# Attention heads in pipeline, two alternating h buffers, and the next unit's front moved ahead of the feed-forward: a hybrid encoder layer on eight cores

## The chip, the cores and the metric

The kernel runs on all 8 cores of one Trainium2 chip. A core has five engines with a queue each: TensorE (PE; its weight loads are shown as PEld), VectorE (DVE), ScalarE (ACT), GpSimd (POOL) and SyncE (SP, which issues the DMAs here). The metric is device microseconds of the slowest core. No data goes between the cores.

## What is computed

One layer of a streaming encoder over two prompt sequences of 8192 frames and 16 short sample sequences of 16 frames. Cut to what matters here:

```
h = rmsnorm(x, g_pre1); z = h @ w_in       # 512 S5 input | 256 pooling input | 256 queries
y_ssm  = glu(gelu(s5_scan(u_ssm)))         # complex diagonal state space, 32 groups x 64 states
y_pool = multiscale_pool(u_pool)           # trailing means over 2/4/8/16 frames, then a linear
y_mem  = memory_attention(q_mem, mk, mv)   # 4 heads of 64 over 256 memory tokens, softmax
gates  = sigmoid(h @ w_gate + b_gate)      # 3 x 1024
merged = gates0*(y_ssm @ w_br_ssm) + gates1*(y_pool @ w_br_pool) + gates2*(y_mem @ w_br_mem)
x  = x + rmsnorm(merged @ w_out, g_post1)
h2 = rmsnorm(x, g_pre2)
a, g = split(h2 @ w_ffn_up)                # 2 x 2816
f  = (gelu(causal_conv3(a) + b_dw) * g) @ w_ffn_down
x  = x + rmsnorm(f, g_post2)
```

Outputs are x for both groups, the memory keys and values, and the last states of S5, pooling and convolution.

## The kernel before

A quarter of one prompt sequence (2048 frames) and two sample sequences belong to each core. The kernel keeps activations transposed (features on partitions) and goes through the frames in units of up to 256: 24 *prefix* units over the frames ahead of the core's own, of which only the S5 state is kept (`front`, then `prefix_wsum`); 8 *main* units of 256 frames; and a last unit of 40 frames with three segments (8 prompt frames and the two samples). `drive` (L922) writes the order:

- `front(d)` (L866): `norm_stats` of x (L579: eight squares on ScalarE into two buffers, eight matmuls with a matrix of ones into one PSUM tile, then scale, square root and reciprocal into `rstd`), `make_h` (L588: eight VectorE operations into `hT`), the two tiles of `w_in`, `pooling`, and `s5_front` (L605). That one transposes, multiplies by `Qm`, evicts into `Sall` and ends with the chain over the states: for a main unit 32 steps of five `tensor_tensor` operations on POOL, each step on the result of the last (L639 to L650). A prefix unit has no chain.
- `back_a(d)` (L901): loads x of the next unit, then `attention`, `merge_branch` 1 and 2 (gates into `gT` on ScalarE, products on VectorE), `s5_back` (L668, which copies `Sall` to `Sbf` on ScalarE first, and so needs the finished chain), `merge_branch` 0, `merge_out` (L789: eight output tiles, evicted to `m2T` on ScalarE, then `resid_norm`, L799: norm of `m2T`, 16 VectorE operations that add it to x), and `ffn_up` (L807).
- `ffn_up` has its own `norm_stats` and `make_h`, again into `hT`, and then 22 tiles j of 16 matmuls each. For each tile ScalarE evicts a into `abuf`, POOL copies two columns of history in and out (L831, L834) and starts the convolution (L839), VectorE does its other two steps (L840, L841), ScalarE the GELU and VectorE the product with g out of PSUM (`stage_b`, one tile late) into `actT`.
- `back_b(d)` (L915): `ffn_down` (L847: eight tiles of 22 matmuls over all of `actT`, evicted to `m2T`), `resid_norm`, store.

For each main unit j the order is `back_a(j)`, `front(j+1)`, `back_b(j)`. So the next unit's front stands between up-projection and down-projection.

Each engine runs its queue in the order in which the Python wrote it; the class `Rec` (L66) adds the semaphore waits from read and written names. One name stands for a whole tile: a reader of `actT` or `hT` waits for the last write to it. Five PSUM banks `pm` rotate through all products (`pmR`, L268). Each weight tile comes by DMA into one of three slots (`wsl`); `wget` (L569) issues the loads up to two tiles ahead, in the order of use, which is found by running `drive` once in advance. x is in one of two buffers by the parity of the unit.

In `attention` (L734) each head does its two score matmuls, two exponentials on ScalarE, then two matmuls with the values and two with ones (for the denominators), then reciprocal and product on VectorE. Heads follow one another:

```python
for h in range(4):
    ...
    mm(p_[:, 0:sn], KT[...], qT[...], True, True, ["KT", "qT"], [pk])
    act(t_[:, 0:sn], p_[:, 0:sn], AF.Exp, [pk], [tk], scale=0.125)
    ...
    mm(po_[0:64, 0:sn], Vb[...], pts[mc][0][:, 0:sn], mc == 0, mc == 1, ...)
    mm(pd_[0:64, 0:sn], onesb[:, 0:64], pts[mc][0][:, 0:sn], mc == 0, mc == 1, ...)
```

Of the kernel before, what the change touches and what calls it, by code (L numbers as in the profile page):

```python
# [10 lines left out]
ALU = mybir.AluOpType  # L11
# [142 lines left out]
def build(M, dbg=False):  # L154
# [127 lines left out]
    P_GP1 = o; o += 8  # L282
# [296 lines left out]
    def norm_stats(src, srck, n):  # L579
# [5 lines left out]
        act(rstd[:, 0:n], rstd[:, 0:n], AF.Sqrt, ["rstd"], ["rstd"])  # L585
        E("dve", ["rstd"], ["rstd"], lambda e, n=n: e.reciprocal(out=rstd[:, 0:n], in_=rstd[:, 0:n]))  # L586

    def make_h(src, srck, n, gi):  # L588
        for kc in range(8):
            gcol = prm[:, P_GV + gi * 8 + kc:P_GV + gi * 8 + kc + 1]  # L590
            stt("dve", hT[:, kc, 0:n], src[:, kc, 0:n], gcol, rstd[:, 0:n], ALU.mult, ALU.mult, [srck, "rstd", "prm"], ["hT"])

    def proj(wt, wk, kcs, colsel, rhs_fn, rhs_keys, n, part=128):
        p_, pk = pmR.next()
# [137 lines left out]
            ts("dve", ypT[:, tl, 0:n], p_[:, 0:n], prm[:, P_PSC + tl:P_PSC + tl + 1], None, ALU.mult, None, [pk, "prm"], ["ypT"])  # L732

    def attention(segs, n):  # L734
        for sg in segs:
            c0, sn, kv = sg["c0"], sg["n"], sg["kv"]
            for h in range(4):
                hq, r0 = h // 2, (h % 2) * 64
                pts = []
                for mc in range(2):  # L740
                    p_, pk = pmR.next()
                    mm(p_[:, 0:sn], KT[r0:r0 + 64, kv, hq, mc * 128:(mc + 1) * 128], qT[r0:r0 + 64, hq, c0:c0 + sn], True, True,
                       ["KT", "qT"], [pk])
                    t_, tk = PTR.next()
                    act(t_[:, 0:sn], p_[:, 0:sn], AF.Exp, [pk], [tk], scale=0.125)
                    pts.append((t_, tk))
                po_, pok = pmR.next()
                pd_, pdk = pmR.next()
                for mc in range(2):
                    mm(po_[0:64, 0:sn], Vb[:, kv, mc, h * 64:(h + 1) * 64], pts[mc][0][:, 0:sn], mc == 0, mc == 1,  # L750
                       ["Vb", pts[mc][1]], [pok])
                for mc in range(2):
                    mm(pd_[0:64, 0:sn], onesb[:, 0:64], pts[mc][0][:, 0:sn], mc == 0, mc == 1, ["onesb", pts[mc][1]], [pdk])
                E("dve", [pdk], ["rden"], lambda e, pd_=pd_, sn=sn: e.reciprocal(out=rden[:, 0:sn], in_=pd_[0:64, 0:sn]))  # L754
                tt("dve", ymT[:, h, c0:c0 + sn], po_[0:64, 0:sn], rden[:, 0:sn], ALU.mult, [pok, "rden"], ["ymT"])

    def merge_branch(b, role, n):
        brdefs = {
            0: (["brs0", "brs1"], 4, 512, 128, lambda kc: yss[:, kc, 0:n], ["yss"]),
            1: (["brp"], 2, 1024, 128, lambda kc: ypT[:, kc, 0:n], ["ypT"]),  # L760
            2: (["brm"], 4, 1024, 64, lambda kc: ymT[:, kc, 0:n], ["ymT"]),
        }
        brn, kcn, bcols, bp, rfn, rkeys = brdefs[b]
        for hf in range(2):
            gwt, gwk = wget(f"gate{b}{hf}")
            gv = wview(gwt, 8, 512)
            for o4 in range(4):
                ot = hf * 4 + o4
                pg, pgk = proj(gv, gwk, range(8), slice(o4 * 128, (o4 + 1) * 128), lambda kc: hT[:, kc, 0:n], ["hT"], n)
                act(gT[:, ot, 0:n], pg[:, 0:n], AF.Sigmoid, [pgk, "prm"], ["gT"],  # L770
                    bias=prm[:, P_BGATE + b * 8 + ot:P_BGATE + b * 8 + ot + 1])
        for bi, nm in enumerate(brn):
            bwt, bwk = wget(nm)
            bv = wview(bwt, kcn, bcols, bp)
            ots = range(bi * 4, bi * 4 + 4) if len(brn) == 2 else range(8)
            for ot in ots:
                csel = slice((ot % 4) * 128, (ot % 4 + 1) * 128) if len(brn) == 2 else slice(ot * 128, (ot + 1) * 128)
                pb, pbk = proj(bv, bwk, range(kcn), csel, rfn, rkeys, n)
                if role == "first":
                    tt("dve", m2T[:, ot, 0:n], pb[:, 0:n], gT[:, ot, 0:n], ALU.mult, [pbk, "gT"], ["m2T"])  # L780
                else:
                    f_, fk = tfR.next()
                    tt("dve", f_[:, 0:n], pb[:, 0:n], gT[:, ot, 0:n], ALU.mult, [pbk, "gT"], [fk])
                    if role == "mid":
                        tt("dve", m2T[:, ot, 0:n], m2T[:, ot, 0:n], f_[:, 0:n], ALU.add, ["m2T", fk], ["m2T"])
                    else:
                        tt("dve", mgT[:, ot, 0:n], m2T[:, ot, 0:n], f_[:, 0:n], ALU.add, ["m2T", fk], ["mgT"])

    def merge_out(n, xb, xk):  # L789
        for hf in range(2):  # L790
            wt_, wk_ = wget(f"out{hf}")
            wv = wview(wt_, 8, 512)
            for o4 in range(4):
                ot = hf * 4 + o4
                p_, pk = proj(wv, wk_, range(8), slice(o4 * 128, (o4 + 1) * 128), lambda kc: mgT[:, kc, 0:n], ["mgT"], n)
                cp("act", m2T[:, ot, 0:n], p_[:, 0:n], [pk], ["m2T"])
        resid_norm(n, P_GP1, xb, xk)

    def resid_norm(n, gofs, xb, xk):  # L799
        norm_stats(m2T, "m2T", n)  # L800
# [6 lines left out]
    def ffn_up(segs, n, first_main, xb, xk):  # L807
        norm_stats(xb, xk, n)
        make_h(xb, xk, n, 1)
        pend = []  # L810

        def stage_b(j, pg, pgk, cb, cbk):
# [6 lines left out]
        for q in range(11):  # L819
            wt_, wk_ = wget(f"up{q}")  # L820
            wv = wview(wt_, 8, 512)
            for jj in range(2):
                j = 2 * q + jj
                pa, pak = proj(wv, wk_, range(8), slice(jj * 128, (jj + 1) * 128), lambda kc: hT[:, kc, 0:n], ["hT"], n)
                pg, pgk = proj(wv, wk_, range(8), slice(256 + jj * 128, 256 + (jj + 1) * 128), lambda kc: hT[:, kc, 0:n], ["hT"], n)
# [40 lines left out]
    def front(d, nxt=None, part="all"):  # L866
        kind, segs, n = d["kind"], d["segs"], d["n"]
        xb, xk = xbufs[d["par"]]
        if part in ("all", "A1"):
            load_x(d)  # L870
            if nxt is not None and kind == "prefix":
                load_x(nxt)
            norm_stats(xb, xk, n)
            make_h(xb, xk, n, 0)
            if part == "A1":
                return
        wt_, wk_ = wget("in0")
        wv = wview(wt_, 8, 512)
        for ot in range(4):
            p_, pk = proj(wv, wk_, range(8), slice(ot * 128, (ot + 1) * 128), lambda kc: hT[:, kc, 0:n], ["hT"], n)  # L880
            cp("act", zs[:, ot, 0:n], p_[:, 0:n], [pk], ["zs"])
        if kind != "prefix" or d["last_prefix"]:
            wt_, wk_ = wget("in1")
            wv = wview(wt_, 8, 512)
            for ot in range(4):
                if kind == "prefix" and ot >= 2:
                    break
                p_, pk = proj(wv, wk_, range(8), slice(ot * 128, (ot + 1) * 128), lambda kc: hT[:, kc, 0:n], ["hT"], n)
# [9 lines left out]
            sg = segs[0]  # L898
            cp("pool", phist[:, :, 0, :], up[:, :, sg["po"] + n - HP:sg["po"] + n], ["up"], ["phist"])

    def back_a(d, nxt=None):  # L901
        segs, n = d["segs"], d["n"]
        xb, xk = xbufs[d["par"]]
        if nxt is not None:
            load_x(nxt)
        attention(segs, n)
# [2 lines left out]
        wg_, wgk_ = wget("glu")  # L909
        s5_back(segs, n, wg_, wgk_)  # L910
        merge_branch(0, "last", n)
        merge_out(n, xb, xk)
        ffn_up(segs, n, d["first_main"], xb, xk)

    def back_b(d):  # L915
# [6 lines left out]
    def drive(descs):  # L922
# [254 lines left out]
```

How the kernel before makes its waits and increments, by code:

```python
            def body(eng):  # L1019
                for it in stream:
                    if it[0] == "w":
                        eng.wait_ge(sems[it[1]], it[2])
                    else:
                        ins = it[1](eng)
                        ins.then_inc(sems[it[2]], it[3])
```

## Time and profile before

| what | value |
|---|---|
| time, median of 3 runs | 3301.47 us (3299.19 to 3305.28) |
| time of the profiled execution | 3301.39 us |
| its span (slowest core, core 5) | 3300.0 us |
| spans of the 8 cores | 3283.7 to 3300.0 us |
| TensorE busy | 1807.0 us (55%) in 16066 matmuls |
| VectorE busy | 1449.5 us (44%) |
| ScalarE busy | 960.6 us (29%) |
| GpSimd busy | 681.0 us (21%) |
| chain that ended last | PE 41%, DVE 24%, ACT 12%, issue 11%, POOL 5%, DMA 5% |

The shares are means over setup, prefix units and main units. A prediction about a change to the main units needs the stretches of one of them: below, one unit is cut at the points where its work changes, and its engines' queues are followed in order of time. In the rows of the timeline the columns are start, duration, engine, line, operation, output and inputs, count, and in brackets how long the engine sat idle before it and who ended that. Several instructions in a row can be merged into one row. L331 is the helper that records every matmul, L299, L307, L311, L315, L319 and L327 are those of the other operations.

### The profile page before, as it was taken

The numbers are of one execution on the slowest core, as the hardware profiler recorded it, in microseconds if no ns is written. First come the engines' busy times: TensorE is split into PE (matmuls) and PEld (weight loads), VectorE is DVE, ScalarE is ACT, GpSimd is POOL, SyncE is SP. The second block draws the span as 40 slices with busy tenths as digits, with TensorE's granted clock in tenths as the row PEclk, the third lists the DMA queues.
The fourth block names the chain that finished last, engine by engine and source line by source line (L and its number), as shares of the span: only waits on it lengthen the run. The fifth ranks groups of instructions, "written<-read, shape, count | busy, mean of one in ns | idle before, by whom it ended". The sixth has DMA issues, their size and how long they took to land.

```text
span 3300.0 us, 52796 instructions; the slowest of 8 cores (3283.7 to 3300.0 us)
## 1 busy us (share of the span) xinstructions
PE 1807.0 (55%) x16066; PEld 1353.7 (41%) x16066; DVE 1449.5 (44%) x2761; ACT 960.6 (29%) x2215; POOL 681.0 (21%) x2374
## 2 busy tenths in 40 slices
PE   0121345545555456675676676675675676676542
PEld 0121234334333334454554554554554454454442
DVE  3764256656655624334434334334244244245321
ACT  0000244344344223233233233232233233233232
POOL 2003400000000051240241241231331332322103
PEclk9999666656656667777877878778777777778655
DMA  9997222212222224353344444344434343344344
GB/s 111 110 109 122 96 65 77 77 52 77 77 56 73 58 71 127 111 165 119 133 152 140 127 142 147 124 140 152 129 130 152 129 152 138 114 143 151 118 165 159
DMA packets 101749, 387.12 MB, mean 117 GB/s; under 512 B 14144, under 2 KB 55744, under 8 KB 71872
## 3 DMA queue, kind: packets, MB, share of 16 engines
q1 hardware_dynamic: 98640, 351.77, 33.5%
q0 software_dynamic: 2832, 31.98, 8.6%
q8 instruction: 134, 2.20, 0.3%
q14 instruction: 143, 1.17, 0.1%
HBM read 406.47 MB, written 41.22 MB: 136 GB/s over the span
## 4 chain that ended last, share of the span: by engine, by line
PE 41%; DVE 24%; ACT 12%; issue 11%; POOL 5%; DMA 5%; DVEq 1%; ACTq 0%; POOLq 0%; SPq 0%
PE p_pm L331 35%; DVE s_hT L311 5%; DMA s_wsl<-wbf 4%; ACT s_Zc L315 4%; DVE s_xT L299 3%; DVE s_rstd L586 3%; PE p_pst L331 3%; ACT s_sq L327 3%; PE p_pt L334 3%; POOL s_Sall L299 2%; DVE s_tf L311 2%; DVE s_actT L299 2%; DMA s_wstage<-wpool 1%; DVE s_rden L754 1%; DVE s_m2T L299 1%
## 5 line engine op out<-in xcount | busy, mean ns | idle before, releaser
L331 PE MATMUL p_pm<-s_hT,s_wsl 128*128 128x256 bf16 (+1 forms) x6272 | 794.3, 292 | 462.4 <-DVE s_hT L311 350.5
L331 PEld LDWEIGHTS p_pm<-s_hT,s_wsl 128*128 128x128 bf16 x6272 | 618.1, 108 | 639.2 <-issue 514.1
L307 DVE TENSOR_SCALAR s_rstd<-p_pst 128x256 f32<-128x256 f32 (+1 forms) x61 | 25.0, 410 | 699.5 <-PE p_pst L331 675.1
L331 PE MATMUL p_pst<-s_sq,s_onesb 128*128 128x256 bf16 (+1 forms) x488 | 150.4, 331 | 302.2 <-ACT s_sq L327 299.1
L311 DVE SCALAR_TENSOR_TENSOR s_cbuf<-s_abuf,s_prm,s_cbuf 128x256 f32<-128x256 f32 (+1 forms) x396 | 182.7, 461 | 245.4 <-POOL s_cbuf L307 223.2
L319 POOL COPY s_abuf<-s_ahist 128x2 f32<-128x2 f32 x242 | 46.2, 191 | 1007.5 <-ACT s_abuf L315 997.3
L331 PEld LDWEIGHTS p_pst<-s_sq,s_onesb 128*128 128x128 bf16 x488 | 49.8, 102 | 398.4 <-issue 397.1
L331 PE MATMUL p_pm<-s_actT,s_wsl 128*128 128x256 bf16 (+1 forms) x1584 | 182.9, 279 | 33.6 <-DMA s_wsl<-wbf 25.1
L299 POOL TENSOR_TENSOR s_Sall<-s_Sall,s_ct 64x64 f32<-64x64 f32 x522 | 165.5, 317 | 75.3 <-POOL s_ct L299 0.4
L315 ACT COPY s_Zc<-p_pt 32x1024 bf16<-32x1024 bf16 (+1 forms) x132 | 132.3, 1002 | 163.5 <-PE p_pt L334 157.3
L331 PEld LDWEIGHTS p_pm<-s_actT,s_wsl 128*128 128x128 bf16 x1584 | 149.2, 104 | 65.3 <-issue 41.5
L315 ACT COPY s_abuf<-p_pm 128x256 f32<-128x256 f32 (+2 forms) x242 | 76.4, 316 | 299.9 <-PE p_pm L331 267.1
L315 ACT CAST s_zs<-p_pm 128x256 bf16<-128x256 f32 (+1 forms) x132 | 48.5, 367 | 388.0 <-PE p_pm L331 387.7
L319 POOL COPY s_phist<-s_up 128x30 f32<-128x30 f32 x12 | 2.5, 208 | 704.6 <-DVE s_up L317 704.3
L334 PE MATMUL p_pm<-s_cst,s_m2T 64*128 64x64 f32 x64 | 8.7, 314 | 250.5 <-DVE s_m2T L304 250.5
L331 PE MATMUL p_pm<-s_U,s_Qm 128*64 128x32 bf16 (+1 forms) x2112 | 117.9, 213 | 41.9 <-ACT s_U L315 28.3
L315 ACT COPY s_m2T<-p_pm 128x256 f32<-128x256 f32 (+1 forms) x144 | 50.8, 353 | 306.0 <-PE p_pm L331 305.5
L331 PEld LDWEIGHTS p_pm<-s_U,s_Qm 128*64 128x64 bf16 x2112 | 115.3, 156 | 44.6 <-issue 44.6
L327 ACT ACTIVATE s_gT<-p_pm,s_prm 128x256 bf16<-128x256 f32 (+1 forms) x216 | 98.2, 454 | 113.2 <-PE p_pm L331 108.5
L586 DVE RECIPROCAL s_rstd<-s_rstd 128x256 f32<-128x256 f32 (+1 forms) x61 | 101.5, 1664 | 61.5 <-ACT s_rstd L327 61.5
L327 ACT ACT_TABLE_LOAD x65 | 83.4, 1283 | 134.7 <-PE p_pm L331 87.1
L334 PE MATMUL p_pt<-s_identb,s_zs 128*32 128x128 bf16 (+1 forms) x1056 | 93.5, 248 | 47.5 <-ACT s_Zc L315 31.9
(136 smaller groups left out, 3080.9 us busy)
## 6 DMA issues: line engine op xcount, KB each, us to landing
s_wsl<-wbf SPq DMA_DIRECT2D x224, 1024.0 KB, 6.0
s_wsl<-wbf SPq DMA_DIRECT2D x72, 704.0 KB, 5.3
wbf<-wsrc POOLq DMA_DIRECT2D x23, 1024.0 KB, 138.8
s_wsl<-wbf SPq DMA_DIRECT2D x36, 512.0 KB, 5.1
s_xT<-xT_p SPq DMA_DIRECT2D x16, 1024.0 KB, 7.3
s_wstage<-xT_p SPq DMA_DIRECT2D x16, 1024.0 KB, 7.1
wbf<-wsrc POOLq DMA_DIRECT2D x8, 704.0 KB, 276.1
yT_p<-s_xT SPq DMA_DIRECT2D x4, 1024.0 KB, 5.8
```

Of the source, the lines that this page charges most:

```text
L299: E(eng, reads, writes, lambda e, out=out, a=a, b=b, op=op: e.tensor_tensor(out=out, in0=a, in1=b, op=op))
L307: e.tensor_scalar(out=out, in0=a, scalar1=s1, scalar2=s2, op0=op0, op1=op1))
L311: e.scalar_tensor_tensor(out=out, in0=a, scalar=s, in1=b, op0=op0, op1=op1))
L315: E(eng, reads, writes, lambda e, out=out, a=a: e.copy(out=out, in_=a))
L319: E(eng, reads, writes, lambda e, out=out, a=a: e.tensor_copy(out=out, in_=a))
L327: E("act", reads, writes, lambda e, out=out, a=a, func=func, kw=kw: e.activation(out=out, in_=a, func=func, **kw))
L331: e.matmul(out, lhsT, rhs, start=start, stop=stop))
L334: E("pe", reads, writes, lambda e, out=out, in_=in_, idn=idn: e.transpose(out, in_, idn))
L586: E("dve", ["rstd"], ["rstd"], lambda e, n=n: e.reciprocal(out=rstd[:, 0:n], in_=rstd[:, 0:n]))
L754: E("dve", [pdk], ["rden"], lambda e, pd_=pd_, sn=sn: e.reciprocal(out=rden[:, 0:sn], in_=pd_[0:64, 0:sn]))
```

## The change

- **Two h buffers.** `hT` and `gT` have the same shape. A table `HB` says which of them holds h and which the gates; `use_h` sets it by the parity of the unit, and `make_h`, `front`, `merge_branch` and `ffn_up` go by it.
- **The back stage is split.** `back_a1` ends with `merge_out`, which no longer calls `resid_norm`. `back_a2` has `resid_norm` and `ffn_up`. For each main unit the order is now `back_a1(j)`, `front(j+1)`, `back_a2(j)`, `back_b(j)`.
- **Attention in two steps.** `s1` has the scores and exponentials of a head, `s2` the matmuls with values and ones, the reciprocal and the product. `s1` of the next head is issued before `s2` of the present one, over the segments of a unit too.

The arithmetic and the number of operations are the same.

```diff
+    HB = {"h": hT, "hk": "hT", "g": gT, "gk": "gT"}
+
+    def use_h(par):
+        if par == 0:
+            HB.update(h=hT, hk="hT", g=gT, gk="gT")
+        else:
+            HB.update(h=gT, hk="gT", g=hT, gk="hT")
+
     def make_h(src, srck, n, gi):
+        hT, hk_ = HB["h"], HB["hk"]
...
     def attention(segs, n):
-        for sg in segs:
+        def s1(sg, h):
...
+        def s2(sg, h, pts):
...
+        items = [(sg, h) for sg in segs for h in range(4)]
+        pend = None
+        for (sg, h) in items:
+            pts = s1(sg, h)
+            if pend is not None:
+                s2(*pend)
+            pend = (sg, h, pts)
+        s2(*pend)
...
-    def merge_out(n, xb, xk):
+    def merge_out(n):
...
-        resid_norm(n, P_GP1, xb, xk)
...
-    def back_a(d, nxt=None):
+    def back_a1(d, nxt=None):
         segs, n = d["segs"], d["n"]
-        xb, xk = xbufs[d["par"]]
+        use_h(d["par"])
         if nxt is not None:
             load_x(nxt)
         attention(segs, n)
...
         merge_branch(0, "last", n)
-        merge_out(n, xb, xk)
+        merge_out(n)
+
+    def back_a2(d):
+        segs, n = d["segs"], d["n"]
+        xb, xk = xbufs[d["par"]]
+        use_h(d["par"])
+        resid_norm(n, P_GP1, xb, xk)
         ffn_up(segs, n, d["first_main"], xb, xk)
...
-            back_a(d, nxt)
+            back_a1(d, nxt)
             if nxt is not None:
                 front(nxt)
+            back_a2(d)
             back_b(d)
```

## Rows read from the trace of the kernel before

**Rows 1.** Stretches of a unit: us; busy PE, PEld, DVE, ACT, POOL; clock; DMA.

```profile
1516.70:1547.83 31.13, 7.22 (x28) 3.36 (x29) 14.89 (x28) 8.63 (x21) 0.00 (x0) 0.57 0.14 55
1547.83:1595.20 47.37, 40.76 (x342) 31.98 (x339) 26.86 (x62) 17.24 (x42) 19.59 (x64) 0.99 0.60 217
1595.20:1637.23 42.03, 19.70 (x202) 15.47 (x203) 16.20 (x33) 10.49 (x22) 2.89 (x7) 0.68 0.18 59
...
sum 241.28, PE 161.10 PEld 119.75 DVE 95.49 ACT 72.50 POOL 69.07; mean PE 26.85 PEld 19.96 DVE 15.91 ACT 12.08 POOL 11.51
```

**Rows 2.** Timeline of POOL: first copy of the up-projection, the chain's ends.

```profile
1547.83 0.19 POOL L319 COPY s_abuf<-s_ahist 128x2 f32<-128x2 f32 x1 [88.03 <-ACT s_abuf L315]
...
1638.67 0.23 POOL L319 COPY s_Sall<-s_Sst 64x64 f32<-64x64 f32 x1 [15.25 <-DVE s_Sall L317]
...
1703.80 0.23 POOL L319 COPY s_Sst<-s_Sall 64x64 f32<-64x64 f32 x1
```

**Rows 3.** Timeline of ACT, the first main unit: the copy of the states.

```profile
1214.78 1.95 ACT L315 CAST s_Sbf<-s_Sall 64x2112 bf16<-64x2112 f32 x1 [32.48 <-POOL s_Sall L299]
```

**Rows 4.** Timeline of PE: output, norm, up-projection, front, down-projection.

```profile
1508.10 8.60 PE L331 MATMUL p_pm<-s_mgT,s_wsl 128*128 128x256 bf16 x64 [4.25 <-DVE s_mgT L299]
1517.87 0.57 PE L331 MATMUL p_pst<-s_sq,s_onesb 128*128 128x256 bf16 x2 [1.17 <-ACT s_sq L327]
...
1545.38 6.98 PE L331 MATMUL p_pm<-s_hT,s_wsl 128*128 128x256 bf16 x48 [7.76 <-DVE s_hT L311]
...
1555.09 1.91 PE L331 MATMUL p_pm<-s_hT,s_wsl 128*128 128x256 bf16 x16 [0.16 <-DVE s_actT L299]
...
1598.25 0.57 PE L331 MATMUL p_pst<-s_sq,s_onesb 128*128 128x256 bf16 x2 [3.06 <-ACT s_sq L327]
...
1637.23 9.11 PE L331 MATMUL p_pm<-s_actT,s_wsl 128*128 128x256 bf16 x66
...
1656.02 2.56 PE L331 MATMUL p_pm<-s_actT,s_wsl 128*128 128x256 bf16 x22 [0.58 <-ACT s_m2T L315]
```

**Rows 5.** Timeline of ACT: last output eviction, table load, the front's last eviction.

```profile
1516.85 0.37 ACT L315 COPY s_m2T<-p_pm 128x256 f32<-128x256 f32 x1 [0.50 <-PE p_pm L331]
...
1521.83 1.28 ACT L327 ACT_TABLE_LOAD   x1 [1.02 <-DVE s_rstd L307]
...
1637.65 0.37 ACT L315 COPY s_Sall<-p_pm 64x256 f32<-64x256 f32 x1 [0.61 <-PE p_pm L331]
```

**Rows 6.** Timeline of DVE: last product of the up-projection; second norm's first.

```profile
1597.97 0.42 DVE L299 TENSOR_TENSOR s_actT<-p_pm,s_tb 128x256 bf16<-128x256 f32 x1 [0.40 <-ACT s_tb L327]
...
1669.38 0.48 DVE L311 SCALAR_TENSOR_TENSOR s_tf<-s_m2T,s_prm,s_rstd 128x256 f32<-128x256 f32 x1
```

**Rows 7.** Timeline of POOL: one operation of chain steps, quiet, then beside the norm.

```profile
1661.62 0.25 POOL L299 TENSOR_TENSOR s_ct<-s_Sall,s_A2p 64x32 f32<-64x32 f32 x1
...
1663.58 0.25 POOL L299 TENSOR_TENSOR s_ct<-s_Sall,s_A2p 64x32 f32<-64x32 f32 x1
...
1669.47 0.51 POOL L299 TENSOR_TENSOR s_ct<-s_Sall,s_A2p 64x32 f32<-64x32 f32 x1
...
1678.94 0.25 POOL L299 TENSOR_TENSOR s_ct<-s_Sall,s_A2p 64x32 f32<-64x32 f32 x1
```

**Rows 8.** The page's DMA issues: count, KB each, median us to landing.

```profile
s_wsl<-wbf SPq DMA_DIRECT2D x224, 1024.0 KB, 6.0
```

**Rows 9.** Timeline of PE: heads and gates of one unit, heads of the last.

```profile
1683.03 0.60 PE L331 MATMUL p_pm<-s_PT,s_onesb 128*64 128x256 bf16 x2 [0.92 <-DVE s_ymT L299]
...
1686.22 0.60 PE L331 MATMUL p_pm<-s_PT,s_onesb 128*64 128x256 bf16 x2 [0.92 <-DVE s_ymT L299]
1686.76 9.71 PE L331 MATMUL p_pm<-s_hT,s_wsl 128*128 128x256 bf16 x64
...
3127.48 0.22 PE L331 MATMUL p_pm<-s_qT,s_KT 64*128 64x16 bf16 x2
...
3128.64 0.22 PE L331 MATMUL p_pm<-s_qT,s_KT 64*128 64x16 bf16 x2
```

More of the change, by code:

```diff
@@ L586, in norm_stats @@
         E("dve", ["rstd"], ["rstd"], lambda e, n=n: e.reciprocal(out=rstd[:, 0:n], in_=rstd[:, 0:n]))
+    HB = {"h": hT, "hk": "hT", "g": gT, "gk": "gT"}
[4 more added lines that the diff above has]
+            HB.update(h=gT, hk="gT", g=hT, gk="hT")
     def make_h(src, srck, n, gi):
+        hT, hk_ = HB["h"], HB["hk"]
         for kc in range(8):
             gcol = prm[:, P_GV + gi * 8 + kc:P_GV + gi * 8 + kc + 1]
-            stt("dve", hT[:, kc, 0:n], src[:, kc, 0:n], gcol, rstd[:, 0:n], ALU.mult, ALU.mult, [srck, "rstd", "prm"], ["hT"])
+            stt("dve", hT[:, kc, 0:n], src[:, kc, 0:n], gcol, rstd[:, 0:n], ALU.mult, ALU.mult, [srck, "rstd", "prm"], [hk_])
     def proj(wt, wk, kcs, colsel, rhs_fn, rhs_keys, n, part=128):
@@ L734, in attention @@
     def attention(segs, n):
-        for sg in segs:
+        def s1(sg, h):
             c0, sn, kv = sg["c0"], sg["n"], sg["kv"]
[L737 to L755, printed above, removed]
@@ new lines, in s1 @@
+            hq, r0 = h // 2, (h % 2) * 64
+            pts = []
+            for mc in range(2):
+                p_, pk = pmR.next()
+                mm(p_[:, 0:sn], KT[r0:r0 + 64, kv, hq, mc * 128:(mc + 1) * 128], qT[r0:r0 + 64, hq, c0:c0 + sn], True, True,
+                   ["KT", "qT"], [pk])
+                t_, tk = PTR.next()
+                act(t_[:, 0:sn], p_[:, 0:sn], AF.Exp, [pk], [tk], scale=0.125)
+                pts.append((t_, tk))
+            return pts
+        def s2(sg, h, pts):
+            c0, sn, kv = sg["c0"], sg["n"], sg["kv"]
+            po_, pok = pmR.next()
+            pd_, pdk = pmR.next()
+            for mc in range(2):
+                mm(po_[0:64, 0:sn], Vb[:, kv, mc, h * 64:(h + 1) * 64], pts[mc][0][:, 0:sn], mc == 0, mc == 1,
+                   ["Vb", pts[mc][1]], [pok])
+            for mc in range(2):
+                mm(pd_[0:64, 0:sn], onesb[:, 0:64], pts[mc][0][:, 0:sn], mc == 0, mc == 1, ["onesb", pts[mc][1]], [pdk])
+            E("dve", [pdk], ["rden"], lambda e, pd_=pd_, sn=sn: e.reciprocal(out=rden[:, 0:sn], in_=pd_[0:64, 0:sn]))
+            tt("dve", ymT[:, h, c0:c0 + sn], po_[0:64, 0:sn], rden[:, 0:sn], ALU.mult, [pok, "rden"], ["ymT"])
@@ L763, in merge_branch @@
         brn, kcn, bcols, bp, rfn, rkeys = brdefs[b]
+        hT, hk_, gT, gk_ = HB["h"], HB["hk"], HB["g"], HB["gk"]
         for hf in range(2):
@@ L768, in merge_branch @@
                 ot = hf * 4 + o4
-                pg, pgk = proj(gv, gwk, range(8), slice(o4 * 128, (o4 + 1) * 128), lambda kc: hT[:, kc, 0:n], ["hT"], n)
-                act(gT[:, ot, 0:n], pg[:, 0:n], AF.Sigmoid, [pgk, "prm"], ["gT"],
+                pg, pgk = proj(gv, gwk, range(8), slice(o4 * 128, (o4 + 1) * 128), lambda kc: hT[:, kc, 0:n], [hk_], n)
+                act(gT[:, ot, 0:n], pg[:, 0:n], AF.Sigmoid, [pgk, "prm"], [gk_],
                     bias=prm[:, P_BGATE + b * 8 + ot:P_BGATE + b * 8 + ot + 1])
@@ L779, in merge_branch @@
                 if role == "first":
-                    tt("dve", m2T[:, ot, 0:n], pb[:, 0:n], gT[:, ot, 0:n], ALU.mult, [pbk, "gT"], ["m2T"])
+                    tt("dve", m2T[:, ot, 0:n], pb[:, 0:n], gT[:, ot, 0:n], ALU.mult, [pbk, gk_], ["m2T"])
                 else:
                     f_, fk = tfR.next()
-                    tt("dve", f_[:, 0:n], pb[:, 0:n], gT[:, ot, 0:n], ALU.mult, [pbk, "gT"], [fk])
+                    tt("dve", f_[:, 0:n], pb[:, 0:n], gT[:, ot, 0:n], ALU.mult, [pbk, gk_], [fk])
                     if role == "mid":
@@ L809, in ffn_up @@
         make_h(xb, xk, n, 1)
+        hT, hk_ = HB["h"], HB["hk"]
         pend = []
@@ L823, in ffn_up @@
                 j = 2 * q + jj
-                pa, pak = proj(wv, wk_, range(8), slice(jj * 128, (jj + 1) * 128), lambda kc: hT[:, kc, 0:n], ["hT"], n)
-                pg, pgk = proj(wv, wk_, range(8), slice(256 + jj * 128, 256 + (jj + 1) * 128), lambda kc: hT[:, kc, 0:n], ["hT"], n)
+                pa, pak = proj(wv, wk_, range(8), slice(jj * 128, (jj + 1) * 128), lambda kc: hT[:, kc, 0:n], [hk_], n)
+                pg, pgk = proj(wv, wk_, range(8), slice(256 + jj * 128, 256 + (jj + 1) * 128), lambda kc: hT[:, kc, 0:n], [hk_], n)
                 ab, cb, abk, cbk = abR.next()
@@ L868, in front @@
         xb, xk = xbufs[d["par"]]
+        use_h(d["par"])
+        hT, hk_ = HB["h"], HB["hk"]
         if part in ("all", "A1"):
@@ L879, in front @@
         for ot in range(4):
-            p_, pk = proj(wv, wk_, range(8), slice(ot * 128, (ot + 1) * 128), lambda kc: hT[:, kc, 0:n], ["hT"], n)
+            p_, pk = proj(wv, wk_, range(8), slice(ot * 128, (ot + 1) * 128), lambda kc: hT[:, kc, 0:n], [hk_], n)
             cp("act", zs[:, ot, 0:n], p_[:, 0:n], [pk], ["zs"])
@@ L887, in front @@
                     break
-                p_, pk = proj(wv, wk_, range(8), slice(ot * 128, (ot + 1) * 128), lambda kc: hT[:, kc, 0:n], ["hT"], n)
+                p_, pk = proj(wv, wk_, range(8), slice(ot * 128, (ot + 1) * 128), lambda kc: hT[:, kc, 0:n], [hk_], n)
                 if ot < 2:
@@ L911, in back_a @@
         merge_branch(0, "last", n)
-        merge_out(n, xb, xk)
+        merge_out(n)
+    def back_a2(d):
+        segs, n = d["segs"], d["n"]
+        xb, xk = xbufs[d["par"]]
+        use_h(d["par"])
+        resid_norm(n, P_GP1, xb, xk)
         ffn_up(segs, n, d["first_main"], xb, xk)
```

## The prediction

> **What bounds the kernel now.** I read first the busy table by stretch, cut at the points where one whole unit of 256 frames changes its work [rows 1]: 241.3 us for one unit, in the order merge output and its norms, up-projection, front of the next unit, down-projection, second norm with attention, merges. No engine is busy throughout; TensorE has 161 of 241 us. So the bound is a chain of short dependent steps, and what matters is which engine's queue each step stands in. Of the first three stretches two are poor: 31.13 us with 7.2 us of matmul (two norms in a row), and 42.03 us with 19.7 us (the next unit's front); the up-projection between them is dense, 40.8 us in 47.37.
>
> Then the queue of GpSimd, POOL [rows 2]. It has two jobs. One is the S5 state chain, 32 dependent steps, issued at the end of `front`: it runs from 1638.67 to 1704.03, 65.36 us. The other is three small operations per feed-forward column tile. Between the two POOL is idle: the first copy of the up-projection at 1547.83 had waited 88.03 us for ScalarE's eviction, not for POOL. So today the chain runs beside down-projection, second norm, attention and the first merges, and is covered. Only before the first unit, which has no down-projection in front of it, does it show: ScalarE waits 32.48 us for the states there [rows 3].
>
> **The change, part by part.** I sum against the profiled execution: span 3300.0 us, time 3301.39, which is 0.08 under the median of the runs shown.
>
> *Two buffers.* `use_h` is Python at build time and adds no instruction. It removes no wait either: `make_h` needs the norm's sums, and those matmuls stand in TensorE's queue behind all readers of the old buffer. The new buffer was last read by the gate products, which end before the output matmuls run. That holds for the 24 prefix units too. Cost and gain 0. The buffer is needed so that the next unit's h outlives the present unit's up-projection.
>
> *The front moves* ahead of `resid_norm` and `ffn_up`. No matmul is added, and each queue runs as written, so the front's matmuls don't fill the norms' gaps: they stand ahead of them. Without any new wait, one unit from the last output matmul (1508.10 + 8.60 = 1516.70 [rows 4]) to the first of down-projection is, before, 31.13 + 47.37 + 42.03 = 120.53 us [rows 1]. After:
> - to the front's first sum matmul: 1.17 us, as now behind the output matmuls [rows 4];
> - the front from there to its last eviction: 1598.25 [rows 4] to 1637.65 + 0.37 [rows 5], 39.77 us;
> - the two norms up to the first POOL copy: 31.13, less 0.52 for an eviction of the output that is long done, less 1.28 for the table load, which the front now takes [rows 5]: 29.33 us;
> - up-projection 47.37 us; then its last product must be ready, at 1597.97 + 0.42 [rows 6] against a matmul end at 1595.20: 3.3 us with the hand-over. Today the front stands behind that tail.
>
> Sum 120.94: **+0.4 us**. The reordering alone buys nothing.
>
> *POOL's queue.* The chain now stands right ahead of the up-projection's copies. It starts 0.65 us after the front's last eviction and takes 65.36 us [rows 2]; the cover in front of the copies is 29.33 us. Who waits: the copy and `tensor_scalar` on POOL, behind them VectorE's two convolution steps, ScalarE's GELU, the product that frees the PSUM bank, and so TensorE, which gets 48 matmuls ahead and stops, as it does now at that place [rows 4].
>
> The chain's length depends on VectorE. A quiet step is 1.96 us (1661.62 to 1663.58); beside the 16 operations of the second norm four steps take 9.47 instead of 7.84 (1669.47 to 1678.94), so 1.6 us, or 0.10 us an operation [rows 7]. Beside it will be the 16 of the first norm and the 8 of `make_h`: 0.9 us more, chain 66.3 us. Bounds: 63 us if nothing disturbs it (32 quiet steps and the two copies), and 75 us if every one of the 24 operations held POOL for its whole 0.48 us [rows 6]. I take 66.3, by the measured steps. The Trainium skill (SBUF — State Buffer, Who interferes with whom) says that a VectorE instruction with two SBUF inputs shares a read interface with GpSimd, and that whoever starts first blocks the other fully. The trace agrees that they disturb each other, at 0.10 us an operation. By full blocking the sum would come to the upper bound, which is a rival below.
>
> Stall: 0.65 + 66.3 - 29.33 = **+37.6 us** per unit, for the seven units whose next front carries 32 steps. The eighth is followed by a front of five steps, about 10 us, inside the cover.
>
> *Restart of the up-projection.* Two tiles are already evicted when POOL comes free, so POOL's second tile need not wait for ScalarE, and the first product comes about 1.4 us sooner; TensorE restarts after the idle, where 48 matmuls took 6.98 us at the start today against 1.91 per 16 later (5.73 for 48) [rows 4], so up to 1.3 us later. I take 0; bounds -6.5 (all three tiles that TensorE has ahead are won, at 2.15 us each) and +2.
>
> *Down-projection* starts right behind dense matmuls: 66 in 9.11 us today against 2.56 per 22 [rows 4], **-1.4 us** (bounds -1.4 and 0). Its weights: the third tile takes the slot that the last up-projection tile frees, in time if it lands within 8 us; I price it 0, at worst one 6 us landing. The loads for the front go into slots freed before the output matmuls begin; a 1 MB load lands in 6.0 us [rows 8]. SP's queue keeps store and input load where they were.
>
> *Second norm.* Its square root now comes behind GELU and pays the table load: **+1.3 us**.
>
> *Attention.* Scores of head h+1 go ahead of the products of head h. But VectorE sets the pace: 3.2 us from head to head (1683.03 to 1686.22 [rows 9]), and TensorE's wait is for a PSUM bank. Five banks rotate. Today the denominators of each head but the first wait for the product of the head before. In the new order those of heads 1 and 2 still do; head 3's fall on a bank already free. So when head 2's product ends, TensorE has the last denominators (0.54 us) and the first of the gate tiles (9.71 us for eight, so 1.2) behind it: **-1.8 us** (bounds 0, and -3.7, all waits for the exponentials). In the first unit this vanishes in the wait for states [rows 3]. The last unit has 12 tiny heads that VectorE doesn't bound; they take 1.16 us each (3127.48 to 3128.64), 0.45 of it waiting for the exponential [rows 9]: about -4 us in all.
>
> **Sum.** Per unit 0.4 + 37.6 - 1.4 + 1.3 - 1.8 = 36.1; seven times, 253; the eighth about +0.3; the last unit's heads -4: +249, so 3550. Norm operations without the chain beside them may run a little shorter; I put the forecast at 3548.
>
> **Rivals.**
> - *The cover is enough.* If POOL's queue didn't hold the copies (a chain that ended within 29 us of the front's last eviction), the unit would change by 0.4 - 1.4 + 1.3 - 1.8 = -1.5 us, with the last heads -14: 3287 us, faster. For it: the chain's work fits many other gaps, and the two norms are idle time on TensorE. Against: 65 us against 29 [rows 1, 2], one queue. Chance 0.02.
> - *POOL is blocked for whole VectorE operations*: chain 75, +8.7 us per unit, about 3610. For it: two VectorE norms now lie beside the chain, not one. Against: the 0.10 us of rows 7. Chance 0.07.
> - *The run-ahead is won*: up-projection catches up 6.5 us, 3503. For it: TensorE has three tiles ready at the release. Against: it has as many in hand at the first product today too, and the later pace is that of a loop through four engines, not of TensorE. Chance 0.06.
> - The forecast itself: 0.85.
>
> **Numbers.** The range takes in the forecast with its bounds for chain, restart and attention, and half of the way to each rival: 3510 to 3595. About 0.2% (6.6 us) is what a measurement tells from no change. Faster has only the first rival, 0.02; 0.01 for something that lands between; slower 0.97.
>
> **What would show it.** In the changed profile POOL runs the chain straight into the first copy, with no idle between; VectorE's first convolution step waits some 35 us for POOL in each of seven units, and TensorE as long for a product of the up-projection, after 48 matmuls. The wait of rows 3 stays, once. The stretch with the two norms is no longer the critical one. It would be wrong if the copies started before the chain's end, or if a unit's period were not near 277 us.

## The result, and the profile after

The changed kernel takes **3554.66 us**, the median of eight runs (3550.43 to 3555.85), against 3304.61 us for the kernel before in as many runs beside it: a ratio of 1.0757, interval 1.0745 to 1.077. The forecast was 3548 us, slower by 247; the median of the first runs was 3301.47, so the measured step from it is 253 us, and 250 against the runs beside it. The profiled execution took 3553.55 us, with a span of 3552.1 us on the slowest core.

From the page, its busy times (part 1) and the chain that ended last (part 4), by engine:

```profile
PE 1812.2 (51%) x16066; PEld 1360.8 (38%) x16066; DVE 1449.6 (41%) x2761; ACT 956.7 (27%) x2215; POOL 693.0 (20%) x2374
PE 37%; DVE 19%; POOL 15%; issue 13%; ACT 10%; DMA 5%; POOLq 1%; DVEq 1%; ACTq 0%; SPq 0%
```

Every engine does the work that it did, to within 12 us of busy time, in as many instructions; the 250 us are idle time. The second line says whose turn it was meanwhile: POOL's share of the critical chain went from 5% to 15%, and no other engine's rose by more than two points. The place is read from a unit, cut as in [rows 1]: front, the two norms, up-projection, its tail, down-projection, second norm with the heads of attention.

```profile
2110.11:2150.62 40.51, 19.82 (x202) 15.52 (x202) 14.49 (x28) 10.39 (x23) 2.16 (x4) 0.66 0.24 85
2150.62:2217.55 66.93, 12.01 (x64) 6.91 (x64) 15.62 (x29) 7.26 (x21) 47.80 (x163) 0.55 0.05 16
2217.55:2265.27 47.72, 37.62 (x304) 29.18 (x304) 27.16 (x62) 16.92 (x42) 19.68 (x65) 0.92 0.53 185
2265.27:2268.61 3.34, 0.00 (x0) 0.03 (x1) 1.74 (x5) 0.66 (x2) 0.73 (x3) 1.00 0.64 169
2268.61:2291.40 22.79, 21.36 (x176) 17.76 (x176) 0.00 (x0) 2.60 (x7) 0.00 (x0) 0.93 0.68 224
2291.40:2314.61 23.21, 7.78 (x33) 3.06 (x33) 13.69 (x23) 8.77 (x20) 0.00 (x0) 0.62 0.24 79
```

One row is out of line: the stretch with the two norms took 31.13 us before and takes 66.93 now, with 12 us of matmul, 16 us of VectorE and 48 us of POOL in it. POOL's own queue in that stretch, in order of time:

```profile
2151.27 0.23 POOL L319 COPY s_Sall<-s_Sst 64x64 f32<-64x64 f32 x1 [14.97 <-DVE s_Sall L317]
...
2171.41 0.24 POOL L299 TENSOR_TENSOR s_ct<-s_Sall,s_A2p 64x32 f32<-64x32 f32 x1
...
2173.37 0.52 POOL L299 TENSOR_TENSOR s_ct<-s_Sall,s_A2p 64x32 f32<-64x32 f32 x1
...
2176.15 0.45 POOL L299 TENSOR_TENSOR s_ct<-s_Sall,s_A2p 64x32 f32<-64x32 f32 x1
...
2178.79 0.25 POOL L299 TENSOR_TENSOR s_ct<-s_Sall,s_A2p 64x32 f32<-64x32 f32 x1
...
2217.38 0.23 POOL L319 COPY s_Sst<-s_Sall 64x64 f32<-64x64 f32 x1
2217.55 0.18 POOL L319 COPY s_abuf<-s_ahist 128x2 f32<-128x2 f32 x1
2218.02 0.56 POOL L307 TENSOR_SCALAR s_cbuf<-s_abuf,s_prm 128x256 f32<-128x256 f32 x1
```

The chain runs from its first copy at 2151.27 to the end of its last at 2217.61, 66.34 us, and the up-projection's first copy starts right behind it, with no bracket: POOL wasn't idle for a moment. In [rows 2] that same copy had waited 88.03 us with POOL free. The middle rows are for a term of the forecast below: a step takes 1.96 us (2171.41 to 2173.37) where VectorE runs only a reciprocal with one SBUF input beside it (2171.44 in VectorE's rows below), as long as in the quiet of [rows 7], and 2.78 and 2.64 us beside the eight operations of `make_h`, which read two tiles in SBUF each.

TensorE's queue, from the output matmuls to the heads of attention, and two heads of the last unit:

```profile
2100.14 9.97 PE L331 MATMUL p_pm<-s_mgT,s_wsl 128*128 128x256 bf16 x64 [3.23 <-DVE s_mgT L299]
2111.09 0.57 PE L331 MATMUL p_pst<-s_sq,s_onesb 128*128 128x256 bf16 x2 [0.98 <-ACT s_sq L327]
...
2178.41 6.68 PE L331 MATMUL p_pm<-s_gT,s_wsl 128*128 128x256 bf16 x48 [8.11 <-DVE s_gT L311]
...
2222.22 7.16 PE L331 MATMUL p_pm<-s_gT,s_wsl 128*128 128x256 bf16 x48 [37.13 <-DVE s_actT L299]
...
2268.61 14.11 PE L331 MATMUL p_pm<-s_actT,s_wsl 128*128 128x256 bf16 x110 [3.35 <-DVE s_actT L299]
...
2314.61 8.71 PE L331 MATMUL p_pm<-s_hT,s_wsl 128*128 128x256 bf16 x64
2324.78 1.50 PE L331 MATMUL p_pm<-s_ypT,s_wsl 128*128 128x256 bf16 x12 [1.46 <-DMA s_wsl<-wbf]
...
3386.22 0.24 PE L331 MATMUL p_pm<-s_PT,s_onesb 128*64 128x16 bf16 x2 [0.49 <-DVE s_ymT L299]
...
3387.31 0.25 PE L331 MATMUL p_pm<-s_PT,s_onesb 128*64 128x16 bf16 x2 [0.49 <-DVE s_ymT L299]
```

The up-projection starts at 2178.41, does 48 matmuls, and then TensorE stands for 37.13 us. The row names a product of VectorE (`actT`), the last link only. VectorE's queue and the waits of the whole run lead one step further back:

```profile
2171.44 1.75 DVE L586 RECIPROCAL s_rstd<-s_rstd 128x256 f32<-128x256 f32 x1 [0.61 <-ACT s_rstd L327]
...
2218.68 1.07 DVE L311 SCALAR_TENSOR_TENSOR s_cbuf<-s_abuf,s_prm,s_cbuf 128x256 f32<-128x256 f32 x2 [40.42 <-POOL s_cbuf L307]
...
2307.61 1.74 DVE L766 RECIPROCAL s_rden<-p_pm 64x256 f32<-64x256 f32 x1
```

```profile
DVE s_cbuf L311 <- POOL s_cbuf L307: 482.3, 198, 41.1
...
PE p_pm L331 <- DVE s_actT L299: 383.3, 148, 37.7
```

VectorE waited 40.42 us for POOL's start of the convolution. In the second block of rows the columns are us in total, times and longest. TensorE's wait for `actT` comes to 383.3 us, the longest 37.7; before it was 106.9 us in 149 times, the longest 5.8. That difference, 276 us, covers the whole loss of 250. Seven of the waits, one per main unit at this same place, last 36.1 to 37.7 us and add up to 257.6.

### The profile page after: what moved, and what is told of

It is laid out like the page before. It is cut to its first block, busy times and chain, and to the rows that moved or that the text cites. A ratio compares the mean times of both kernels' runs of the same rounds, so it can differ in the third digit from the quotient of the medians.

```text
span 3552.1 us, 52800 instructions; the slowest of 8 cores (3530.2 to 3552.1 us)
## 1 busy us (share of the span) xinstructions
PE 1812.2 (51%) x16066; PEld 1360.8 (38%) x16066; DVE 1449.6 (41%) x2761; ACT 956.7 (27%) x2215; POOL 693.0 (20%) x2374
## 3 DMA queue, kind: packets, MB, share of 16 engines
q14 instruction: 143, 1.17, 0.1%
## 4 chain that ended last, share of the span: by engine, by line
PE 37%; DVE 19%; POOL 15%; issue 13%; ACT 10%; DMA 5%; POOLq 1%; DVEq 1%; ACTq 0%; SPq 0%
PE p_pm L331 32%; POOL s_Sall L299 6%; POOL s_ct L299 6%; DMA s_wsl<-wbf 4%; ACT s_Zc L315 4%; DVE s_xT L299 3%; PE p_pt L334 3%; PE p_pst L331 2%; DVE s_rstd L586 2%; ACT s_sq L327 2%; DVE s_gT L311 2%; DVE s_hT L311 2%; DVE s_actT L299 1%; DMA s_wstage<-wpool 1%; DVE s_m2T L299 1%
## 5 line engine op out<-in xcount | busy, mean ns | idle before, releaser
L331 PE MATMUL p_pm<-s_hT,s_wsl 128*128 128x256 bf16 (+1 forms) x3440 | 417.0, 286 | 412.4 <-DVE s_actT L299 215.2
L331 PE MATMUL p_pm<-s_gT,s_wsl 128*128 128x256 bf16 x2832 | 384.7, 302 | 298.2 <-DVE s_gT L311 161.6
L331 PEld LDWEIGHTS p_pm<-s_hT,s_wsl 128*128 128x128 bf16 x3440 | 323.1, 109 | 506.6 <-issue 441.6
L331 PEld LDWEIGHTS p_pm<-s_gT,s_wsl 128*128 128x128 bf16 x2832 | 298.1, 108 | 385.2 <-issue 322.4
L331 PE MATMUL p_pm<-s_U,s_Qm 128*64 128x32 bf16 (+1 forms) x2112 | 117.9, 213 | 43.1 <-ACT s_U L315 28.3
```

What stands on the lines that cost most here:

```text
L331: e.matmul(out, lhsT, rhs, start=start, stop=stop))
```

## The experiments

**The theory** is the forecast's: the move put the state chain on POOL directly ahead of the up-projection's three POOL operations, and seven units pay for it. **The rivals**: the loss comes from the move of the front as a whole (later weights, a cold start of the up-projection), from the two buffers, or from the heads' new order.

### The chain alone put back behind the up-projection

Everything else of the change stays, the front's move too.

```diff
     def s5_front(segs, n, prefix=False):
...
         if prefix:
             return
+
+    def s5_chain(segs):
         for sg in segs:
...
         front(mains[0])
+        s5_chain(mains[0]["segs"])
...
             back_a1(d, nxt)
             if nxt is not None:
                 front(nxt)
             back_a2(d)
+            if nxt is not None:
+                s5_chain(nxt["segs"])
             back_b(d)
```

> The changed kernel with one part undone: the 32-step state chain is issued on POOL after the up-projection, not before it; the front's matmuls stay where the change put them. If the stall is POOL's queue, 37 us go in each of seven units: 3555 - 260 = about 3295 us, and no long wait is left at the start of the up-projection. The chain then starts about 1 us after the last convolution step and is wanted some 70 us later by ScalarE; it takes 65, so no new wait. Rival, that the moved front itself costs the time (its place between output and norms, weights, or TensorE's clock after the idle): stays above 3500 us.

Measured: 3292.95 us, ratio 0.9971 to the kernel before (0.9956 to 0.9987). Of TensorE's queue in one unit, the up-projection's start:

```profile
2310.47 7.43 PE L331 MATMUL p_pm<-s_hT,s_wsl 128*128 128x256 bf16 x48 [7.75 <-DVE s_hT L311]
...
2318.56 1.91 PE L331 MATMUL p_pm<-s_hT,s_wsl 128*128 128x256 bf16 x16 [0.66 <-DVE s_actT L299]
```

After the same 48 matmuls the wait is 0.66 us in place of 37.13. The place of the chain in POOL's queue is worth 261.7 us (3554.66 less 3292.95), close to the 257.6 us of the seven stalls. So the whole loss comes from the chain's place; the front's move without it loses nothing, and the rivals of later weights and of a cold start fall with it.

### The move undone, heads and buffers kept

```diff
             back_a1(d, nxt)
+            back_a2(d)
             if nxt is not None:
                 front(nxt)
-            back_a2(d)
             back_b(d)
```

> The changed kernel with the front back between up-projection and down-projection; two buffers and heads in pipeline stay. If the heads are worth 1.8 to 3.3 us in seven units and 4 us in the last, 3301 becomes about 3275 to 3285 us. Rival, that the time won is given back in the wait for the weights of the pooling branch, which are queued behind the load of x: within 5 us of the kernel before.

Measured: 3291.3 us, ratio 0.9967 (0.9949 to 0.9986), less gain than expected. The two last experiments ran side by side and differ by 1.7 us, inside their intervals: a front ahead of the norms and one behind the up-projection cost the same, as the forecast's +0.4 us per unit had it. The heads gave only 10 us here. A part of what is missing is in the weights: the pooling branch waits for a DMA now, which shows in the waits of the instructions that read its tile `ypT` (us, times; slowest core):

```profile
  DMA s_wsl<-wbf: 9.8, 2
```

It is not the same on all cores: five others lose 1.7 to 7.3 us there and two nothing; in the kernel before no core waits at this place.

### The heads in the old order, the move kept

The code of attention is that of the kernel before. Put shortly, in the changed kernel's terms (the order is the same, the text of the edit is not):

```diff
         items = [(sg, h) for sg in segs for h in range(4)]
-        pend = None
         for (sg, h) in items:
             pts = s1(sg, h)
-            if pend is not None:
-                s2(*pend)
-            pend = (sg, h, pts)
-        s2(*pend)
+            s2(sg, h, pts)
```

> The changed kernel with the heads one after another as before; front moved, two buffers. By the sum, 17 to 27 us slower than the changed kernel: 3570 to 3580 us. If the heads do nothing, 3555.

Measured: 3572.35 us, ratio 1.0807 (1.0775 to 1.0839), against the changed kernel's 1.0757. The heads' new order is worth 17.7 us in the changed kernel by the medians; with the intervals of the two ratios that is 17 us, give or take 11. So it is no part of the loss; it hides some of it.

### Half of the chain, and a quarter

The dose: 16 and 8 of the 32 steps are done, in the same place.

```diff
-            for c in range(cn):
+            for c in range(min(cn, 16)):
```

with 8 in place of 16 in the second kernel.

> The changed kernel with 16 of the 32 steps of each chain left out, so the states of the later chunks are not computed. If the chain is on the path in seven units and in the first unit's wait for states, each loses 16 x 1.96 = 31.4 us: 3555 - 8 x 31.4 = 3304 us, and 6 us of the stall are left per unit. If the stall is not the chain's, only the first unit gains: 3523 us.

> The changed kernel with 24 of the 32 steps of each chain left out, so most states are not computed. With half of the chain, 5.9 us of the stall were left in each unit and 3.0 in the first unit's wait. If the cover in front of the copies is what decides, only these go: 3305 - 7 x 5.9 - 3 = about 3260 us, and the stall's row is gone. If the chain's work costs time wherever it lies, the next 8 steps are worth 8 x 15.7 us: 3179 us.

Measured: 3304.7 us with 16 steps (ratio 1.001, 0.998 to 1.004) and 3254.83 us with 8 (0.9848, 0.9832 to 0.9864). TensorE's queue at the up-projection with 16 steps:

```profile
2050.70 7.43 PE L331 MATMUL p_pm<-s_gT,s_wsl 128*128 128x256 bf16 x48 [8.18 <-DVE s_gT L311]
...
2063.39 7.90 PE L331 MATMUL p_pm<-s_gT,s_wsl 128*128 128x256 bf16 x48 [5.25 <-DVE s_actT L299]
```

The stall after 48 matmuls is 5.25 us here, and with 8 steps there is none at that place. The first 16 steps taken out give 250 us, the next 8 give 50 us, so the price of a step is not even: it is paid in full only where the chain is longer than the cover of some 30 us. Of the 50 us, seven stalls of 4.9 to 5.9 us are 36.9, and the first unit's wait for the states, 3.0 us with 16 steps, is gone with 8. The remaining 10 us weren't followed. The mean granted clock rose from 0.733 to about 0.738 of full speed between the two; whether that is a cause of the rest or only comes with the shorter waits, no run here shows.

### The two buffers alone

From the changed kernel, the move is undone and attention has the code of the kernel before, so that only `HB` and `use_h` are left of the change:

```diff
             back_a1(d, nxt)
+            back_a2(d)
             if nxt is not None:
                 front(nxt)
-            back_a2(d)
```

> The kernel before with the two alternating buffers alone: order of the stages and of the heads as before. By the prediction 0: within 0.2% of the kernel before, 3301 us. If a wait of make_h for readers of the old buffer had mattered in the 24 prefix units or the main units, faster by 5 us or more.

Measured: 3302.43 us, ratio 0.9996 (0.9986 to 1.0007): nothing, as forecast.

### Where the heads' gain went: the input load on SP's queue

SP issues the load of the next unit's x ahead of attention, and the weight tiles behind it. With the attention shorter, the tile for the pooling branch comes late. From the kernel with the move undone, the load goes behind the pooling branch, and in a second kernel behind the memory branch.

```diff
-        if nxt is not None:
-            load_x(nxt)
         attention(segs, n)
         merge_branch(1, "first", n)
+        if nxt is not None:
+            load_x(nxt)
         merge_branch(2, "mid", n)
```

> The run move_undone with the load of the next x issued after the pooling branch's weight tile and not before it. In its profile the pooling branch waited 9.8 us in all for weights. If that wait gives back what the heads win, it goes: about 3281 us. Rival, the wait moves to the next weight tile: 3291.

Measured: 3320.15 us, ratio 1.0048 (1.0033 to 1.0063): a miss, 29 us slower than with the load in its old place where a gain or nothing was expected. The wait had moved one branch on, and grown. TensorE in the memory branch of one unit:

```profile
1715.62 6.98 PE L331 MATMUL p_pm<-s_ymT,s_wsl 64*128 64x256 bf16 x32 [7.47 <-DMA s_wsl<-wbf]
```

and SP's queue at that time:

```profile
1697.99 0.57 SPq L337 DMA_DIRECT2D s_wstage<-xT_p  x1
...
1700.26 58.27 SPq L337 DMA_DIRECT2D s_wsl<-wbf  x9
```

The x tile is issued at 1697.99, just ahead of the weight tile at 1700.26, on whose landing the memory branch then waits 7.47 us. In the whole run the readers of `ymT`, the memory branch's tile, wait 43.1 us for weights in nine units on this core, and 24 to 34 us on the others, where no core of the kernel before waits more than 3.1:

```profile
  DMA s_wsl<-wbf: 43.1, 9
```

> The run x_load_later with the same further step. That run lost 33.6 us to weights of the memory branch. If x finds room in the S5 back stage, where TensorE uses one small weight tile in some 30 us, neither branch waits: 3291 less the 9.8 us of move_undone, about 3281 us. Rival, the wait moves once more: 3300 or above.

Measured: 3282.49 us, ratio 0.9924 (0.9897 to 0.9951). The trace of the run with the load behind the pooling branch has 43.1 us for the memory branch, not the 33.6 of the expectation; the wait is gone here. TensorE's waits for weights in the whole run on the slowest core, in three kernels: before, with the move undone, and with the load in its last place:

```profile
PE p_pm L331 <- DMA s_wsl<-wbf: 43.7, 37, 3.3
```

```profile
PE p_pm L331 <- DMA s_wsl<-wbf: 54.3, 35, 5.3
```

```profile
PE p_pm L331 <- DMA s_wsl<-wbf: 36.1, 26, 4.7
```

Between the last two they fall by 18 us on the slowest core; the median of the eight cores falls by 7, from 42.0 to 35.0 us. The time falls by 8.8 us by the medians of the runs (3291.3 to 3282.49) and by 14 by the ratios (0.0043), whose intervals just touch. With the x load out of the weights' way the new heads are worth some 19 to 25 us on the kernel before, where they gave 10 us with it in the old place: 25 against the runs beside this one, whose median is 3308, and 19 against the 3301 of the runs beside the others.

### The overlap written out by hand

The runs so far say that moving the whole stage bought nothing on these queues, which run in order. If the norms' gaps are to be filled, the instructions of front and norms have to alternate in each queue. This kernel keeps the two buffers and the heads in pipeline and does that by hand:

- the squares and sums of the next unit's x stand between the gate tiles of merge 0, its reciprocal and `make_h` beside the output matmuls;
- the squares of the output and of the down-projection are made beside the evictions, with four `sq` buffers in place of two;
- the next unit's two `w_in` tiles come behind the output, and the residual additions of the first norm alternate with the transposes of the next `s5_front`, one buffer key for each of x's eight tiles;
- the second norm's statistics and `make_h` stand beside the rest of `s5_front`, then the up-projection;
- behind it come the chain on POOL and the pooling on VectorE, whose matmuls go into the middle of the down-projection;
- the evictions of the next unit's `w_in` products and those in `s5_front`, which ScalarE and VectorE shared, are all on ScalarE.

The core of it:

```diff
+            merge_branch(0, "last", n, hook=lambda ot: sq_mm(xb2, xk2, ot, n2), after=aft)
+            norm_recip(n2)
+            use_h(nxt["par"])
+            make_h(xb2, xk2, n2, 0)
...
         merge_out(n)
...
+            gen = s5_front_gen(nxt["segs"], n2, True)
...
+        def each(ot):
+            pendm.append(sq_mm(xb, xk, ot, n))
+            if gen is not None and ot in (1, 3, 5):
+                next(gen)
+            flush(1)
+
+        resid_ops(n, P_GP1, xb, xk, each)
...
         ffn_up(segs, n, d["first_main"], xb, xk)
...
+            s5_chain(nxt["segs"])
+            pool_pre(nxt["segs"], n2, ..., pe_="dve")
+            mid = lambda: pool_mm(n2)
+        ffn_down(n, xb, xk, mid)
```

In the first run of it the load of x stands behind the pooling branch.

> A further version, the same arithmetic: the next unit's front woven into the present unit's norms in the order in which the queues are written. The sums of squares of the next x go between the gate tiles, make_h beside the output matmuls, the input projections and transposes between the two norms, sums of squares beside the evictions of output and down-projection; pooling and the chain after the up-projection, pooling on VectorE; x loaded after the pooling branch's weights. If only the queues' order keeps front and norms apart, the stretch from the last output matmul to the up-projection shrinks from some 70 us to 22 to 25: 3293 less 8 x 45, 2930 us (2890 to 3000). If the engines collide in the woven order, above 3100.

Measured: **2914.18 us**, ratio 0.8811 (0.8794 to 0.8828). The queue of TensorE from the output to the up-projection (the helper has line 341 here):

```profile
1837.58 1.04 PE L341 MATMUL p_pm<-s_hT,s_wsl 128*128 128x256 bf16 x8
1838.91 6.27 PE L341 MATMUL p_pm<-s_hT,s_wsl 128*128 128x256 bf16 x56
...
1855.55 3.56 PE L341 MATMUL p_pm<-s_U,s_Qm 128*64 128x32 bf16 x64 [1.18 <-ACT s_U L325]
1859.14 7.26 PE L341 MATMUL p_pm<-s_gT,s_wsl 128*128 128x256 bf16 x48
```

and of POOL, the two ends of the chain:

```profile
1909.78 0.23 POOL L329 COPY s_Sall<-s_Sst 64x64 f32<-64x64 f32 x1
...
1976.30 0.23 POOL L329 COPY s_Sst<-s_Sall 64x64 f32<-64x64 f32 x1
```

From the last output matmul to the first of the up-projection it is 21.6 us, with the next unit's front inside (the 64 small matmuls end 0.03 us before the up-projection starts); the changed kernel needs 68.3 us for the same (2110.11 to 2178.41). The chain begins at 1909.78, well behind the up-projection's start at 1859.14, and holds none of its operations back. Its own end is close: in four of the later units ScalarE waits for the states, 6.2 us in all, and TensorE waits for ScalarE's copy only in the first unit. With the x load in the same place behind the pooling branch, the kernel without the weaving took 3320.15 us, so the woven order is worth 406 us; it is 377 against the load's old place. The several edits of this kernel weren't run one by one, so how this divides among them stays open.

Last, the same with the x load behind the memory branch:

```diff
         merge_branch(1, "first", n)
-        if nxt is not None:
-            load_x(nxt)
         merge_branch(2, "mid", n)
+        if nxt is not None:
+            load_x(nxt)
```

> The woven version with the load of the next x issued one weight tile later still, after the memory branch's tile and before those of the S5 back stage. In the woven profile the memory branch waited 42.1 us in nine units for its weights, which are queued behind x. If that wait is bandwidth and order, it goes: 2914 - 35 to 40 = about 2877 us. Rival, that the next queue member (glu and first gate tiles) waits instead: 2905 to 2914.

Measured: **2865.34 us**, ratio 0.866 (0.8624 to 0.8697), the fastest version. The readers of `ymT` wait 1.6 to 5.4 us for weights on the eight cores, where they waited 22.0 to 44.6. Against the kernel with the load in the same place and no weaving, 3282.49 us, it is 417 us.

## Why the prediction was right, and where a term was off

The sign, the place, the mechanism and the size held. Here is one unit, from the last output matmul on, as forecast and as the traces give it. The unit is the one of the rows above, set against the one of [rows 1]:

| term | forecast, us | measured, us |
|---|---|---|
| to the front's first sum matmul | 1.17 | 0.98 |
| front to its last eviction | 39.77 | 39.53 |
| last eviction to the chain's start | 0.65 | 0.65 |
| chain | 66.3 | 66.34 |
| first copy to last up-projection matmul | 47.37 | 47.72 |
| tail | 3.3 | 3.34 |
| down-projection, change | -1.4 | -1.6 |
| second norm, change | +1.3 | +0.44 |
| heads to the first matmul of the pooling branch, change | -1.8 | -1.7 |
| whole unit, change | +36.1 | +36.5 |

The whole unit goes from the last output matmul to that of the next unit. The rows of the table give +35.1 of its +36.5; the other 1.4 us lie in the merges and weren't followed. One pair of units can mislead, so here are the same stretches as means of all seven: from output to down-projection 122.8 us before and 160.3 after, +37.5 (forecast +38.0); down-projection 24.64 and 23.79, -0.9 (-1.4); from there to the next output 96.6 and 95.8, -0.8 (-0.5 for second norm and heads together). A unit takes 244.0 us before and 279.9 after, +35.9 in place of +36.1, and seven times that is 251 of the 252 us between the two profiled executions. That it comes as close as this is in part luck, since smaller terms were off in both directions:

- **The chain and its queue** carried the sum, and that is no luck: the length came out by the measured steps. The operations beside it cost 3.0 us over the quiet 63.3, 0.13 us for each of the 24, where 0.10 was taken; those of `make_h` cost 0.18 each (1.5 us over two steps). The rival by which POOL stands for whole VectorE operations, a chain of 75 us, is out: 0.13 us is a quarter of an operation's 0.48. The Trainium skill (SBUF — State Buffer, Who interferes with whom) says that a VectorE instruction with two SBUF inputs contends with a GpSimd instruction that reads SBUF, and calls the ports that the two share an exclusive lock. These rows agree that they contend, at 0.13 us an operation. A lock for the whole of each operation, by which the chain would have taken 75 us, they do not show.
- **The cover is enough** fell with the copy at 2217.55, right behind the chain. How much cover there is, 30 us, the half chain confirmed from the other side: 16 steps stand out by 5 us, 8 don't.
- **The run-ahead is won** fell too. TensorE restarts after 37.13 us of idleness with three tiles in hand, and the stretch is 47.72 us against 47.37. Its granted clock there is 0.92 against 0.99 in [rows 1] and the length hardly differs: that fits a pace set by the loop through POOL, VectorE and ScalarE, and not by TensorE. The restart was priced 0 and measured +0.35.
- **The down-projection** came out near the forecast by another way than was said. It was to start right behind dense matmuls; but the forecast's own tail lies in between, and TensorE has just stood for 3.35 us (2268.61). The matmuls take 21.5 us (14.11 and 7.37) and took 21.8 in the unit before, so they are hardly faster. The rest of the 1.6 us is less waiting between them, 1.3 us in place of 2.7, most of it for weights, and over the seven units the down-projection takes anything from 22.0 to 26.2 us. The term is right by luck.
- **The second norm** was taken 0.9 us too dear. The table load is there (1.28 us), but the 16 operations run in 7.4 us in place of 8.0, now that the chain is not beside them. The forecast had named this and left it out of the term.
- **The heads of a full unit** gain as forecast. From the first reciprocal to the gate tiles it is 7.00 us (2307.61 to 2314.61) against 9.34 before (1677.42 to 1686.76), 2.3 less, and the 64 gate matmuls take 8.71 against 9.71 in [rows 9]. But 1.46 us of it is given back at once, in the wait for the pooling branch's weights at 2324.78, which before began without one, at 1696.30:

```profile
1677.42 1.74 DVE L754 RECIPROCAL s_rden<-p_pm 64x256 f32<-64x256 f32 x1
```

```profile
1696.30 1.31 PE L331 MATMUL p_pm<-s_ypT,s_wsl 128*128 128x256 bf16 x10
```

- **The last unit's heads** were oversized: about -4 us was forecast for 12 of them, and a head takes 1.09 us (3386.22 to 3387.31) against 1.16, which makes 0.8 for all. The wait for the exponential is gone, and 0.49 us of waiting for a PSUM bank, freed by VectorE, has taken its place. For all heads together the forecast had seven times 1.8 and 4, 16.6 us. The run with the old heads gives 17.7 by the medians and 12.2 by the profiled executions (3565.77 less 3553.55), too wide apart to test it closely.
- **A term priced at nothing without a look at its cover** was the load queue: "SP's queue keeps store and input load where they were." It does, but attention behind it became shorter, and that had been the cover of the weight tiles queued after the load. In the changed kernel this costs little beside the stall (4.6 us in three units on the slowest core). With the stall gone, the load's old place costs 9 to 14 us against the best one, where the heads had won some 19 to 25.

## What to carry to other kernels

Before a stage is moved, list every queue on which it issues, and read for each what stands next there. A chain of dependent small steps on a quiet engine is free only as long as nobody queued behind it is wanted, and its price is its length less the cover, the time until the next one in its queue is wanted. Where queues run in order, moving a stage as a block into idle time fills nothing; its instructions have to alternate with the waiting ones in every queue. Here a kernel that does that, with the other edits named above, was worth some 410 us where the block move was worth none. When a stage gets shorter, look again at the bulk transfers that it covered.

## What was not expected of the hardware

The place of one 1 MB load in SP's queue moved the whole time by over 1%, with the same bytes and no other edit: the ratio to the kernel before is 0.9967 ahead of attention (3291.3 us), 1.0048 behind the first branch (3320.15) and 0.9924 behind the second (3282.49). In the woven kernel the step from the second place to the third was 1.5 points of the ratio, 2914.18 to 2865.34 us.
